# SyncE stores before it loads ahead, the first norm in mid-stage, eight casts a stage in a hybrid encoder layer with routed experts

### What is the reference?

```python
h = rmsnorm(x, norm1_g)
q, k, v, cb, cc, cx, g_attn, g_conv = split(h @ w_in)
attn = windowed_gqa(rope(rmsnorm(q)), rope(rmsnorm(k)), v, sink)     # |i-j| <= 128
conv = cb * (conv3(cc * cx, conv_w) + conv_b)
merged = sigmoid(g_attn) * (attn @ w_attn_proj) + sigmoid(g_conv) * (conv @ w_conv_proj)
x = x + merged @ w_out
h2 = rmsnorm(x, norm2_g)
# router: top-1 of 4 groups, then top-2 of its 8 experts, 32 experts in all
x = x + sum over the 2 experts of gate * ((silu(h2 @ w_gate[e]) * (h2 @ w_up[e])) @ w_down[e])
```

### What does the change do?

SyncE's order in a stage: before, each load of x for the first norm stood between the stores and the load of the residual; now both residual stores, both h2 stores and both residual loads come first, and the two loads of x for the first norm last. The first norm on VectorE moves from the gated products into the middle of the stage, with its square on ScalarE and its reciprocal root on GpSimd for the second half. GpSimd issues eight casts a stage, so that they spread over 16 stages and not 14.2.

```diff
@@ ScalarE, in the stage loop
                 cc_copy(n, 3)
+                x_square(it + 2, 1)
                 aT_copy(i0)
...
                 gate_tanh(it, 2)
-                x_square(it + 2, 1)
                 gate_tanh(it, 3)
@@ VectorE, in the stage loop
                 u_mult(n, 2)
+                h_norm(it + 2, 0)
                 h2_norm(p, 1)
...
                 conv(it, 3)
+                h_norm(it + 2, 1)
                 logits(p)
                 q_norm(n, 0)
-                h_norm(it + 2, 0)
                 gated(it, 0)
...
                 gated(it, 3)
-                h_norm(it + 2, 1)
                 gated(it, 4)
@@ GpSimd
             def expert_cast(s, place):
-                part = 9 * s + place
+                part = 8 * s + place
...
                 halo(n)
+                x_rstd(it + 2, 1)
                 expert_cast(it, 4)
...
                 expert_cast(it, 6)
-                x_rstd(it + 2, 1)
                 merge(it, 2)
...
                 merge(it, 5)
-                expert_cast(it, 8)
                 merge(it, 6)
@@ SyncE
                 x2_store(p, 0)
-                if it >= -1:
-                    x_load(it + 3, 0)
                 x2_store(p, 1)
                 h2_store(p, 0)
                 xr_load(it, 0)
-                if it >= -1:
-                    x_load(it + 3, 1)
                 h2_store(p, 1)
                 xr_load(it, 1)
+                if it >= -1:
+                    x_load(it + 3, 0)
+                    x_load(it + 3, 1)
```

### What does the profiler show before the change?

How to read it: one execution, slowest core, us unless ns; L and a number is a source line. 1 busy time by engine, 2 the same in 40 slices (tenths; PEclk the granted TensorE clock), 3 DMA queues, 4 the chain that set the end, 5 groups by cost and what they waited for, 6 DMA issues and landing times.

```text
span 1674.9 us, 34678 instructions; the slowest of 8 cores (1608.0 to 1674.9 us)
## 1 busy us (share of the span) xinstructions
PE 1224.6 (73%) x9858; PEld 836.8 (50%) x9858; DVE 837.3 (50%) x1913; ACT 667.6 (40%) x1294; POOL 774.0 (46%) x1133
## 2 busy tenths in 40 slices
PE   2679879988999898999989985278878877840000
PEld 1457666665776676667667753134444433420000
DVE  2235555554665465656656654346444433433346
ACT  1336445445455355545545541044444434430000
POOL 4334544544654554555455422635544434434332
PEclk9789989999999999999999997599999999975555
DMA  9999999899889988898999327899989699759998
GB/s 199 176 150 123 159 83 109 143 98 113 136 128 92 153 111 112 128 155 93 118 173 95 78 64 162 227 335 324 296 277 305 228 321 340 256 192 337 316 322 337
DMA packets 111172, 316.72 MB, mean 189 GB/s; under 512 B 23533, under 2 KB 26990, under 8 KB 106496
## 3 DMA queue, kind: packets, MB, share of 16 engines
q0 software_dynamic: 67904, 169.04, 59.9%
q1 hardware_dynamic: 38480, 128.70, 25.7%
q10 hardware_dynamic: 4608, 16.78, 2.5%
HBM read 389.99 MB, written 143.16 MB: 318 GB/s over the span
## 4 chain that ended last, share of the span: by engine, by line
PE 39%; DMA 27%; issue 10%; DVE 9%; POOL 7%; another core or an unknown queue 4%; ACT 3%; DVEq 1%; SPq 0%; ACTq 0%; POOLq 0%
DMA arena<-x 9%; DMA arena<-y_scr,arena 8%; DMA arena<-web_scr,arena 7%; PE ps L421 6%; PE ps L591 6%; PE ps L331 6%; PE ps L610 3%; PE ps L445 3%; PE ps L410 2%; DMA arena<-w_in 2%; PE ps L370 2%; PE ps L342 2%; PE ps L578 1%; PE ps L432 1%
## 5 line engine op out<-in xcount | busy, mean ns | idle before, releaser
L421 PE MATMUL ps<-arena 128*128 128x256 bf16 x2048 | 254.1, 278 | 3.8 <-issue 2.6
L591 PE MATMUL ps<-arena 128*128 128x512 bf16 x768 | 208.1, 400 | 43.2 <-DMA arena<-web_scr,arena 36.2
L421 PEld LDWEIGHTS ps<-arena 128*128 128x128 bf16 x2048 | 201.2, 99 | 36.2 <-issue 5.8
L1497 POOL DMA_INDIRECT arena<-web_scr,arena x96 | 94.9, 988 | 192.0 <-PE ps L610 166.8
L751 ACT ACTIVATE arena<-ps 128x512 bf16<-128x512 f32 x128 | 76.3, 597 | 194.2 <-PE ps L421 143.8
L331 PE MATMUL ps<-arena 128*128 128x256 bf16 x1024 | 134.7, 286 | 22.4 <-DMA arena<-w_in 12.3
L1376 POOL TENSOR_TENSOR arena<-arena 128x256 bf16<-128x256 f32 x128 | 104.8, 827 | 97.6 <-DVE arena L1000 92.0
L1000 DVE SCALAR_TENSOR_TENSOR arena<-arena,ps 128x512 f32<-128x512 bf16 x128 | 86.7, 687 | 110.9 <-PE ps L435 81.4
L714 ACT ACTIVATE arena<-ps,arena 128x512 bf16<-128x512 f32 x188 | 125.2, 683 | 42.1 <-PE ps L370 30.2
L1276 DVE SCALAR_TENSOR_TENSOR arena<-arena,ps 128x256 f32<-128x256 bf16 x96 | 40.5, 422 | 189.3 <-ACT arena L865 161.5
L591 PEld LDWEIGHTS ps<-arena 128*128 128x128 bf16 x768 | 72.6, 101 | 122.6 <-issue 63.4
(11 more groups left out here) (205 smaller groups left out, 2497.4 us busy)
## 6 DMA issues: line engine op xcount, KB each, us to landing
web_scr<-we_l POOLq DMA_DIRECT2D x128, 384.0 KB
y_scr<-arena SPq DMA_DIRECT2D x96, 512.0 KB
arena<-x SPq DMA_DIRECT2D x64, 512.0 KB, 8.9
out<-arena SPq DMA_DIRECT2D x32, 512.0 KB
arena<-out SPq DMA_DIRECT2D x32, 512.0 KB, 10.6
out<-arena ACTq DMA_DIRECT2D x32, 512.0 KB
h_scr<-arena SPq DMA_DIRECT2D x32, 256.0 KB
arena<-w_in POOLq DMA_DIRECT2D x3, 2048.0 KB, 61.8
```

The lines of the kernel that those rows point to most:

```text
L421: ins = e.matmul(pg[:, half * 256:(half + 1) * 256], lhsT=Win[:, k, base + m * 128:base + (m + 1) * 128], rhs=hT[s % 2][:, k, :], start=(k ...
L591: ins = e.matmul(psb[1 + t % 2][:, :], lhsT=XT[t % 3][:, k, :], rhs=Wge[w][:, k, :], start=(k == 0), stop=(k == 7))
L1497: e.indirect_dma_start(out=Wall[w], out_offset=None, in_=web_d[:, :], in_offset=bass.IndirectOffsetOnAxis(ap=widx[:, b:b + 1], axis=0), bo ...
```

### What were the times without the change?

| | before |
|---|---|
| time, median of 3 runs | 1742.38 us (1674.45 to 1811.15) |
| the profiled execution's own time | 1676.41 us |
| span of its slowest core, core 5 | 1674.9 us |
| span of its fastest core, core 2 | 1608.0 us |
| busy PE, DVE, ACT, POOL | 1224.6, 837.3, 667.6, 774.0 us |
| chain that ended last: PE, DMA, issue | 39%, 27%, 10% |
| in that chain, loads of x | 9% |
| cast DMAs, bytes read each | x128, 384.0 KB |
| mean granted clock, core 5 and core 2 | 0.887 and 0.893 |

### What was expected?

A first-phase stage was taken as bounded by TensorE, or by a DMA loop when residual rows come late. About 30 us off the fast profiled 1675 us gave about 1645 us; predicted 1648 us, range 1600 to 1715 us.

### What happened to the run time?

Change in run time: +2.5%.

The changed kernel took 1738.53 us in the median of 4 runs (1709.95 to 1775.75); the kernel before 1720.97 us in the median of 4 (1674.45 to 1811.15). The ratio is 1.0246 with a 95% interval of 1.0163 to 1.0329: slower, but whether by more than 2% the interval leaves open.

A forecast was written before the change was run, and what follows sets the result against it.

The forecast's parts named there:

- The second residual load goes out too late, VectorE idles on it, and masks and TensorE behind it.: First phase, before the output projection: VectorE idles 55.1 us on core 5, 43.7 on core 2; TensorE 29.5 on masks.
- The loads of x are taken a stage ahead and have the slack. It adds no work; a norm among the masks can delay TensorE a little.: First-phase stages: issuing x loads after the residual loads and moving the first norm costs little; no size was given.
- I take 30 us off: Whole kernel: the gain booked from TensorE's 29.5 us of waits on the masks, off the fast profiled 1675 us.
- The cross-check with the better core, 39 us: First-phase stages: 56.3 us on core 5 against 53.5 on core 2, so about 14 x 2.8 = 39 us to gain.
- The later casts cost a few us where the phases meet.: Handover from phase one to phase two: casts running later cost a few us, and phase two is unchanged.
- strongest way to the other side: Start of phase two: stage 15 casts collide with the residual's reload, 40 us lost, gain under 15 us: 1700 us, slower.

### Why was the prediction wrong?

The main cause: the wait for residual rows was removed, but TensorE idled as long as before, because the two parts of the change that were put at nearly nothing, the early norm and the eight casts a stage, cost time by themselves. Done alone to the kernel before, the early norm made it 1.0206 times as long (1.0052 to 1.0359) and eight casts a stage 1.0124 times (1.0037 to 1.0211). SyncE's new order, the part that removes the wait, did not cost: taken back out of the changed kernel, it left times of 1732.69 to 1758.30 us against 1706.38 and 1717.31 us. In the fifteen stages TensorE's idle time was 84.7 us a core before and 87.7 us after; 16.4 us less on the masks and on the copy of h2 were paid back by 12.4 us more of "issue", idle time before which the profile shows nothing to wait for, and a wait for the load of the router's weights that was 4.0 us longer. A stage took 59.27 us before and 59.30 us after. The handover between the phases grew by 6.1 us.

As far as the parts done alone show, that is why nothing was gained. The measured ratio of 1.0246 is another matter: between the two profiled executions the slowest core got 50.0 us slower and the mean of the eight only 5.5 us; the slowest stood 67 us above the mean and not 22.5 us. Why the cores spread stays open, and on a second chip the same kernel stood at 1.003 times the kernel before.

**"The second residual load goes out too late, VectorE idles on it, and masks and TensorE behind it."** Right, and shown: with the change that wait fell from 42.0 us a core to none, and TensorE's wait on the masks from 23.2 to 11.5 us.

**"The loads of x are taken a stage ahead and have the slack. It adds no work; a norm among the masks can delay TensorE a little."** This is the step that failed: the early norm and the moved loads were put at nothing in the sum. With 124 of the 128 casts left out neither kernel waited for residual rows, so there was nothing to gain, and the changed one still had 40.8 us of idle time on TensorE in fifteen stages where the kernel before had 29.1 us, and a stage of 55.1 us in place of 54.0 us (cores 0 to 3, the undisturbed die of both). There the loss was mostly "issue", 9.0 us and not 1.4, and it is that of the early norm and SyncE's order together.

One way of this loss is seen. The loads had slack; what shares the DMA engines with them had none. In the kernel before 7% of SyncE's 4096-byte packets started in late attention and the first gates, where such a packet took 419 ns against 252 ns elsewhere; in the changed kernel it was 39%, at 479 ns, and the hardware queue's share of the DMA engines rose from 25.7% to 34.0% for the same bytes. The packets that bring instructions are listed among the same 16 engines' queues. Of those of 16,384 bytes, 27 in the eight cores' fifteen stages took over 3 us, and 12 before; 18 of the 27 landed inside an idle stretch of TensorE of over 1 us, against 16 of the 333 that took under 1.2 us, and of all 56 idle stretches in which one landed, about half ended 1.0 to 1.6 us after the landing. "Issue" in stretches with such a landing rose from 6.2 to 21.3 us a core, and the rest of "issue" did not rise. That late instructions are the cause is read from these coincidences and is not shown directly. The Trainium skill says in "DMA: Bandwidth & Descriptors", section "Issuing engines are not separate DMA queues", that DMAs started by different engines run on the same 16 DMA engines and interleave; the trace agrees, by the 252 to 280 ns of a 4096-byte packet beside casts, outside the slow part of the stage, against 199 to 200 ns where they were left out. In its section "Queues, rings and completion order" it has each DMA engine take turns between its queues at the granularity of a packet; no run here separates that from contention in memory.

But moved loads do not by themselves make the kernel slower. SyncE's order done alone put 39% of the packets into that stretch and had 54.0 us of "issue", and its mean over the eight cores was 1660.1 us in its one undisturbed execution, against 1678.3 to 1686.4 us of the kernel before. The rival is the norm's place in VectorE's order, among the masks. With the early norm TensorE waited 14.4 us a core on the masks and the copy of h2, and 5.2 us with the norm put back late in the otherwise changed kernel (cores 4 to 7, same chip); with the early norm alone it was 15.6 us, with SyncE's order alone 5.0 us (cores 0 to 3, another chip), though the early norm alone also leaves VectorE 7.5 us of waiting for residual rows. How the 2% of the early norm divide between this and the DMA engines no run here tells.

**"I take 30 us off."** The term was a wait of TensorE on one cause, 29.5 us, and it was booked as time. It measured as 11.7 us less on that cause and nothing less in the sum. The cross-check with the better core, 39 us, had two faults: from the first to the last add of 56 lie thirteen periods and not fourteen, and the difference between two cores of one run was taken for something that the change would remove. By gate matmuls the two cores stood at 59.97 and 57.27 us a stage, a difference near the one forecast, but the cores of the changed kernel lie further apart, from 56.03 to 63.17 us.

**"The later casts cost a few us where the phases meet."** Right in kind, too small: eight casts a stage reach into stage 15, where SyncE reloads residual rows for the second phase. The reload slips from before the last output projection into the scatter and gather of the token rows. The handover grew by 6.1 us in the changed kernel, and with nine casts put back it fell from 65.0 to 57.2 us on one chip. Eight casts alone had a handover of 69.0 us where SyncE's order alone, with nine casts, had 57.8 us on the same chip. The prediction's strongest way to the other side was that the last casts hold up the second phase by 40 us; it was the right mechanism and a part of the loss, not the whole.

**Which part costs.** The early norm and eight casts, each alone, cost. SyncE's new order alone did not: its one undisturbed time was 1684.12 us against 1701.55 to 1720.77 us, and the whole change with the norm put back late gave 1668.54 us against 1697.61 to 1718.85 us. Each of these two is one execution, the lowest of seven and of four, so that the order alone is a gain over the kernel before is likely and not shown.

**Left open.** Why a packet takes two to three times as long in late attention and the first gates, with the casts (419 ns against 252) and nearly without them (566 ns against 199), no run here tells. Nor why the changed kernel's cores spread: in the profile cores 2, 3, 6 and 7 had packets of 309 to 344 ns on the hardware queue and the most "issue" time (50.5 to 72.2 us), cores 0, 1, 4 and 5 had 245 to 263 ns and 16.9 to 29.8 us. On the second chip the spread was 93 us with other cores in front. And the measured loss on the two chips differs, 2.5% and about 0.3%, which the runs do not size.

### What carries over to other kernels?

A wait that ends late on a DMA can be taken away and give nothing, if what makes room for it (here a norm moved among the masks, and casts moved into the last stage) costs as much. Transfers that are moved can also land in a stretch where another user of the DMA engines has no slack; look at the time per packet in the stretch where the transfers will go, not only at the wait they leave. Idle time of TensorE that no semaphore explains can come from the same place, where packets that bring instructions share the DMA engines with heavy transfers. And change one thing at a time in a tuned pipeline: here two of three parts cost time by themselves, and the third did not.

### What did the runs show of the hardware?

- Instructions come in by DMA while the kernel runs: in 15 stages each core of the changed kernel fetched about 63 packets of 16,384 bytes. The median was 1.0 us, the longest 9.8 us, and 27 of 508 took over 3 us; with 124 of the 128 casts left out it was 11 of 511, and in the kernel before 12 of 508 and 2 of 507. Of the 27, 18 landed inside an idle stretch of TensorE of over 1 us. Idle stretches with no wait that the profile shows, such as one of 6.73 us, stand in the middle of a group of equal matmuls, and TensorE can come back at the lower clock: after a gap of 6.73 us 16 matmuls of 128x256 took 3.57 us, where 32 of them had taken 3.73 us ahead of it (granted clock 0.50 after, 1.00 before).
- A load issued on SyncE's queue took 0.2 to 0.5 us to issue in the stretch shown; the 11.28 us of the row that merges two loads are 0.8 us of issue and a wait for VectorE between them.
- With 124 of the 128 casts left out of the kernel before, SyncE's 4096-byte packets took 566 ns in late attention and the first gates and 199 ns elsewhere, means of cores 0 to 3.
